# Another order of copy, turning, value product and norm in both attention mixers

### What does this kernel compute?

```python
# mixer 0: 16 heads, 8 x 16 neighbourhood window with relative bias, and all context keys
s_win = jnp.einsum('bcqhd,bicjhd->bhcqij', q_r, k_r).astype(jnp.float32) + bias
s_ctx = jnp.einsum('bcqhd,bkhd->bhcqk', q_r, kc).astype(jnp.float32)
p = jax.nn.softmax(jnp.concatenate([s_win, s_ctx], axis=-1), axis=-1).astype(v.dtype)
o = (jnp.einsum('bhcqij,bicjhd->bcqhd', p_win, v_r)
     + jnp.einsum('bhcqk,bkhd->bcqhd', p_ctx, vc))
...
# mixer 1: grouped queries, a band of +-128 tokens, a sink logit, and all context keys
s_win = jnp.where(valid, jnp.einsum('bqhgd,bkhd->bhgqk', qb, kb).astype(jnp.float32), NEG_INF)
s_ctx = jnp.einsum('bqhgd,bkhd->bhgqk', qb, kc).astype(jnp.float32)
p = jax.nn.softmax(jnp.concatenate([s_win, s_ctx, s_sink], axis=-1), axis=-1).astype(v.dtype)
o = (jnp.einsum('bhgqk,bkhd->bqhgd', p[..., :n_win], vb)
     + jnp.einsum('bhgqk,bkhd->bqhgd', p[..., n_win:n_win + C], vc))
```

### What was edited?

In the loop of both mixers TensorE takes the value product of the tile two back right after the turning, ahead of the projection piece; before, it took that of the last tile, after the projection piece. ScalarE's copy of a turned tile becomes a step of its own, behind the exponential of two tiles ahead. VectorE's copy stays where it was, and the norm of a group of four follows it one iteration later than before. Turning and sending out of the normed group move by one iteration too. No operation is added or removed.

```diff
--- before.py
+++ after.py
@@ -346,15 +346,17 @@
 
         def turned(x):
             tile = tl[x] if x < N else None
-            og = group_at(x - 6) if l == 0 else None
+            og = group_at(x - 7) if l == 0 else None
             if tile or og:
                 steps.append(("T", l, X + x, x, tile, og))
 
         def product(x):
             if 0 <= x < N:
                 steps.append(("PV", l, X + x, x, tl[x]))
-                if x % 4 == 3:
-                    steps.append(("norm", l, X + x - 3, G + x // 4))
+
+        def normed(x):
+            if 0 <= x < N and x % 4 == 3:
+                steps.append(("norm", l, X + x - 3, G + x // 4))
 
         steps.append(("zero", l))
         spread(0)
@@ -365,7 +367,9 @@
         for x in range(N + 7):
             scores(x + LEAD)
             turned(x)
-            done = group_at(x - 5) if l == 1 else None
+            product(x - 2)
+            normed(x - 2)
+            done = group_at(x - 6) if l == 1 else None
             if done:
                 steps.append(("oT",) + done)
             if x < N:
@@ -388,7 +392,8 @@
                     for _ in fill:
                         pass
             exponentials(x + LEAD)
-            product(x - 1)
+            if x < N:
+                steps.append(("copy", l, X + x, x, tl[x]))
             if x % 2:
                 affine("pool")
         steps.append(("release", l, holds))
@@ -955,8 +960,8 @@
                     base = 1024 * (y % 2)
                     e.activation(out=Pw[l][:, y % 2, 0:n + 256 + l], in_=psum[:, base + 512 - n:base + 768 + l], func=AF.Exp,
                                  scale=1.0, bias=nm[:, x % 4:x % 4 + 1], accum_out=sums[:, x % 16:x % 16 + 1]).then_inc(s_ex, 1)
-                elif st[0] == "T" and st[4] and turned_by_act(st[1], st[3]):
-                    _, l, x, y, tile, og = st
+                elif st[0] == "copy" and turned_by_act(st[1], st[3]):
+                    _, l, x, y, tile = st
                     nk = tile[3] + 256
                     w.wait_ge(s_T, n_turn_at[x])
                     if y >= 2:
```

### Where does the old version spend its time?

The page is one execution under the profiler, slowest core; times in us unless marked ns, Lnnn a source line. Parts: engine busy times, 40 slices in busy tenths (PEclk is TensorE's granted clock), DMA queues, the critical chain, the costliest instruction groups (busy, mean ns, idle before and its releaser), DMA issues.

```text
span 3335.4 us, 62234 instructions; the slowest of 8 cores (3320.2 to 3335.4 us)
## 1 busy us (share of the span) xinstructions
PE 3103.9 (93%) x22456; PEld 1743.2 (52%) x22456; DVE 1546.4 (46%) x2765; ACT 1313.3 (39%) x2610; POOL 649.1 (19%) x1315
## 2 busy tenths in 40 slices
PE   4999999889999899999999999999788889999997
PEld 2454554576776544555544555555566664444443
DVE  2223225577777773232245222227578887322226
ACT  1210115366666564201144300125478885420127
POOL 2100001443222241000013000004453322100000
PEclk9999999899999999999999999999899999999998
DMA  9331530322322204305402413320111101431302
GB/s 186 83 61 15 87 54 13 53 45 42 55 48 43 35 3 74 61 13 89 70 17 36 79 35 64 64 48 7 30 20 19 19 14 28 76 54 24 53 10 101
DMA packets 107627, 161.07 MB, mean 48 GB/s; under 512 B 64448, under 2 KB 64704, under 8 KB 106688
## 3 DMA queue, kind: packets, MB, share of 16 engines
q0 software_dynamic: 42144, 126.50, 22.2%
q1 hardware_dynamic: 65184, 30.59, 3.5%
HBM read 262.55 MB, written 8.39 MB: 81 GB/s over the span
## 4 chain that ended last, share of the span: by engine, by line
PE 83%; DVE 5%; issue 5%; ACT 4%; DMA 2%; POOL 1%; ACTq 0%; DVEq 0%; POOLq 0%
PE psum L1173 39%; PE psum L1221 19%; PE psum L1259 4%; PE psum L1229 3%; PE psum L1347 3%; ACT work L956 3%; PE psum L1390 2%; PE psum L1266 2%; DVE nm L1107 2%; PE psum L1285 2%; PE psum L1317 1%; PE psum L1243 1%; PE psum L1326 1%; PE psum L1244 1%; DMA ring<-w_mod 1%
## 5 line engine op out<-in xcount | busy, mean ns | idle before, releaser
L1173 PE MATMUL psum<-uT,ring 128*128 128x512 bf16 (+1 forms) x6688 | 1349.3, 363 | 25.0 <-DVE uT L1029 14.8
L1173 PEld LDWEIGHTS psum<-uT,ring 128*128 128x128 bf16 x6688 | 650.7, 98 | 706.1 <-issue 38.8
L878 ACT ACTIVATE arena<-psum 128x512 f32<-128x512 f32 (+1 forms) x418 | 235.6, 564 | 1368.2 <-PE psum L1173 1366.4
L1035 DVE TENSOR_TENSOR arena<-psum,arena 128x512 bf16<-128x512 f32 (+1 forms) x418 | 271.5, 649 | 1048.7 <-ACT arena L878 1048.7
L1221 PE MATMUL psum<-arena,ring 128*128 128x512 bf16 (+1 forms) x3344 | 688.9, 362 | 0.0
L1107 DVE TENSOR_REDUCE nm<-psum 128x1 f32<-128x641 f32 (+3 forms) x544 | 421.9, 776 | 185.3 <-PE psum L1322 115.8
L1221 PEld LDWEIGHTS psum<-arena,ring 128*128 128x128 bf16 x3344 | 326.8, 98 | 340.0
L956 ACT ACTIVATE work<-psum,nm 128x641 bf16<-128x641 f32 (+3 forms) x544 | 412.4, 758 | 179.0 <-DVE nm L1107 173.4
L1052 DVE SCALAR_TENSOR_TENSOR hT<-psum,raw,hT 128x512 f32<-128x512 f32 (+1 forms) x376 | 266.9, 710 | 416.8 <-PE psum L1221 377.7
L836 POOL TENSOR_SCALAR uT<-hT,Acol,raw 128x512 bf16<-128x512 f32 (+1 forms) x202 | 191.3, 956 | 471.2 <-DVE hT L1076 470.3
L1347 PE MATMUL psum<-cst,work 128*128 128x128 bf16 x2528 | 231.1, 220 | 0.4 <-ACT work L956 0.2
(11 more groups left out here) (104 smaller groups left out, 2870.1 us busy)
## 6 DMA issues: line engine op xcount, KB each, us to landing
ring<-ffn_w_in POOLq DMA_DIRECT2D x88, 512.0 KB, 8.3
ring<-w_mod POOLq DMA_DIRECT2D x72, 512.0 KB, 7.0
ring<-ffn_w_out POOLq DMA_DIRECT2D x40, 512.0 KB, 6.8
hT<-xT SPq DMA_DIRECT2D x4, 2048.0 KB, 15.7
outT<-hT SPq DMA_DIRECT2D x16, 512.0 KB, 2.7
ring<-na_w_qk POOLq DMA_DIRECT2D x8, 512.0 KB, 5.2
arena<-ring SPq DMA_DIRECT2D x256, 16.0 KB, 1.8
work<-ring SPq DMA_DIRECT2D x256, 16.0 KB, 1.8
```

The costliest lines, as they stand in the source:

```text
L878: e.activation(out=sa[:, n_av % 2, 0:n], in_=banks[n_av % 2][:, 0:n], func=AF.Silu).then_inc(s_sa, 1)
L1035: e.tensor_tensor(out=gT[:, jl, off:off + n], in0=banks[2 + n_av % 2][:, 0:n], in1=sa[:, n_av % 2, 0:n], op=ALU.mult).then_inc(s_g, 1)
L1173: m = e.matmul(banks[bank][:, 0:w], lhsT=of(kc), rhs=uT[:, kc, off:off + w], start=(kc == 0), stop=(kc == KC - 1))
```

### What were the times without the change?

| what | value |
|---|---|
| time, median of 3 runs | 3336.84 us (3335.05 to 3373.26) |
| the profiled execution's own time, its span on the slowest core | 3336.9 us, 3335.4 us |
| span of the 8 cores | 3320.2 to 3335.4 us |
| PE (TensorE matmul) busy | 3103.9 us, 93% |
| DVE (VectorE) busy | 1546.4 us, 46% |
| ACT (ScalarE) busy | 1313.3 us, 39% |
| POOL (GpSimd) busy | 649.1 us, 19% |
| loop of mixer 0 | about 640 to 1155 us of the span |
| loop of mixer 1 | about 2385 to 2765 us of the span |

### What did the forecast say?

In mixer 1 no engine is full; a ring of scores, maximum, exponential and the scores two tiles on bounds it. 20 + 7 - 5 + 4 = 26 us less gives 3311 us, between 3290 and 3335; chance 0.95 within 2%.

### Did it help?

The kernel now needs 1.2% more time.

The changed kernel takes 3381.68 us (median of 17 runs) against 3339.3 us of the kernel before (17 runs); the ratio is 1.0124, 95% interval 1.0108 to 1.0141. By the ratio 41 us came in where 26 us less had been forecast. Some executions of all these kernels have one die at a lower granted clock; the ratios in this document leave them out, and the medians over all runs do not.

A forecast was written before the change was run, and what follows sets the result against it.

The forecast's parts named there:

- The norm: Mixer 1: with the product right after the turning, VectorE starts the norm without standing for it; 7 of 17.5 us gained.
- The exponential: Mixer 1: with ScalarE's copy behind it, it starts about 0.4 us earlier on up to 101 waits; half counted, 20 us.
- The eviction: On ScalarE, ahead of the exponential: it ends later because the projection piece ends later by one product; 5 us lost.
- Mixer 0: Its loop: TensorE busy 470.63 of 515 us and mostly bound by itself; 4 of its 44 idle us gained.
- The way to the other side: Turning waits for a late copy, evictions delay exponentials about 0.2 us on some 150 tiles: 30 us in, 15 out, 3350 us.

### Why was the prediction wrong?

- **The main cause of the measured loss.** The change moves the norm of each group of four tiles one iteration later, and that puts it into the iteration in which VectorE also copies a turned P. Before, it stood in one in which ScalarE does the copy. Copy (0.48 us) and norm (0.17 and 0.42 us in mixer 1, 0.17 and 0.86 us in mixer 0) then stand one behind the other ahead of the next maximum, and the maximum, the exponential and TensorE's scores and product wait. With only the copied tiles shifted by one (ScalarE takes the second of each four in mixer 0 and the odd ones in mixer 1), so that norm and VectorE's copy are apart again, the changed kernel was 1.0043 of the kernel before instead of 1.0124: 27 of 41 us, all of the loss in mixer 0 (523.9 us for its loop became 499.8; before the change 501.2) and about 7 of 17 us in mixer 1. The same shift in the kernel before brings the meeting about and cost 12 us. The prediction looked at how much each engine has to do in a window, which the change leaves alone, and not at which iteration the operations of VectorE fall into.

- **The norm: the product right after the turning was to let VectorE start the norm without standing for it, for 7 of 17.5 us.** This is the step that failed. VectorE's own wait for the product ahead of the norm did go (35.7 us before, 1.0 us after). But the prediction had no term for the iteration into which the norm comes, and VectorE's copy stands in it. TensorE's wait for the norm rose, from 27.5 to 38.4 us in mixer 0 and from 18.1 to 19.9 us in mixer 1. With the copied tiles shifted it is 18.6 and 2.9 us, so the shorter wait that was forecast is there once copy and norm are apart.

- **The exponential was to start about 0.4 us earlier on up to 101 waits, half of it counted: 20 us.** This term was too large as well. The copy did hold exponentials, but the 0.4 us came from one stretch of the timeline. Over mixer 1 of the kernel before, exponentials with no eviction ahead of them started 0.15 us after their maximum at best and 0.19 us on the mean; all that they were late beyond 0.15 us comes to 11 us. And the delay moved instead of going: exponentials of even tiles went from 0.19 and 0.26 us to 0.15 and 0.16 us behind their maxima, those of odd tiles from 0.16 and 0.15 us to 0.30 and 0.28 us, because the copy now stands ahead of the next tile's. With the copy alone put back, the changed kernel was at 1.0114 against 1.0124, within the intervals the same; mixer 1 was even 6.5 us shorter.

- **The eviction: a projection piece ends later by one product, and its eviction, ahead of the exponential on ScalarE, with it: 5 us lost.** The delay came, in about the size forecast: 0.14 us on each of 28 exponentials of mixer 1, 4 us, and 0.16 us on each of 97 of mixer 0. How much of it the time felt isn't shown. With the copied tiles shifted, putting the exponential ahead of the eviction took mixer 1 from 386.0 to 371.4 us and the kernel to 0.9986 of the one before, and mixer 0 gained nothing (499.8 and 499.6 us).

- **Mixer 0 was taken to be bound mostly by TensorE, with 4 of its 44 idle us to gain.** It lost 23 us (501.2 to 523.9). It was bound so in most places, but in the one place in each group where norm and copy meet, VectorE sets the pace: it is idle for only 0.18 us of the 1.56 us between the two maxima there.

- **The way to the other side** that was named, a turning that waits for a late copy and evictions that hold exponentials by 0.2 us more on 150 tiles, with 3350 us, had the second part nearly right in size (0.14 to 0.16 us on 125). The turning waited for ScalarE's late copy only twice, 1.3 us in all. It didn't have the norm, which is the larger.

Why the same meeting costs 12 us in the kernel before and 27 us in the changed order is in part seen: in the kernel before VectorE stood 35.7 us ahead of the norm anyway, and with the copy put there 10.7 us, while the changed order has 1.0 us of such a wait to fill. No run tries that by itself. What stays open is the other 10 us of mixer 1's loss, and in mixer 1 why putting the copy back and shifting the copied tiles each undo the loss of the last head pair (44.1 us in the changed kernel, 42.2 and 41.8 us with one or the other, 41.9 us before). No run tells these apart.

### What carries over to other kernels?

In a software pipeline whose operations alternate between two engines, moving one operation by one iteration changes which others it meets. Before such a move write down, for each place in the period, what each in-order engine does there, and look at the fullest place instead of the mean share. If the period's pattern can be shifted with it, as the copied tiles here, shift it in the same edit. And where a ring through several engines sets the pace (here scores, maximum, exponential, and the scores two tiles on), put what feeds it ahead of what only has to be done some time: the exponential ahead of the eviction gave 15 us in mixer 1, and nothing in mixer 0.

### What did the runs show of the hardware?

Moving ScalarE's copy (0.70 us for 128x640, 200 of them) behind the next exponential, with nothing else changed, cost 2.84% of the whole kernel: TensorE waited for it 179 times, 170.6 us in all. And the copy of a 128x640 bf16 tile from PSUM took VectorE 0.48 us where ScalarE took 0.70 us, while the maximum over 128x641 f32 took VectorE 0.82 us. The Trainium skill ("VectorE: DVE Perf Modes", section "Why PSUM operands drop a tier") states that an operand in PSUM allows VectorE the two-element rate of mode 2×_1P at most, and f32 the single rate. The 0.48 and 0.82 us for nearly the same width agree with that but don't test it, as one is a copy and the other a maximum.
